# First chunks term by term, GpSimd for x's difference, pool stores on ScalarE's queue, later key round and last-pair steps

**Trace summary.** One profiled execution on the slowest core, in us unless ns is written; L12 is line 12 of the kernel. 1 busy time (PEld: TensorE's weight loads), 2 busy tenths in 40 slices (PEclk: granted clock), 3 DMA queues, 4 the chain that ended last, 5 costly groups with the idle time before them and its releaser, 6 DMA issues.

```text
span 1869.9 us, 39178 instructions
## 1 busy us (share of the span) xinstructions
PE 1823.1 (97%) x15889; PEld 1741.4 (93%) x15889; DVE 1377.9 (74%) x2440; ACT 1028.4 (55%) x2299; POOL 119.9 (6%) x156
## 2 busy tenths in 40 slices
PE   6999999999999999999999999999999989999998
PEld 6999999999999999999999998999999879998886
DVE  7777877878787887868788786777785857886442
ACT  6445446567575766657666675555554434454331
POOL 1100000101010010101001010000000110000000
PEclk9999999999999999999999999999999999999999
DMA  6352365555375554646545365455545755467402
GB/s 190 100 136 69 104 164 154 138 147 157 98 197 144 149 136 137 162 112 185 145 141 157 103 172 140 125 164 151 149 119 181 235 188 146 114 197 285 148 23 90
DMA packets 332133, 273.51 MB, mean 146 GB/s; under 512 B 12841, under 2 KB 283650, under 8 KB 331298
## 3 DMA queue, kind: packets, MB, share of 16 engines
q1 hardware_dynamic: 302528, 201.43, 38.1%
q0 software_dynamic: 12992, 39.57, 7.6%
q10 hardware_dynamic: 16434, 30.00, 4.5%
HBM read 225.22 MB, written 46.79 MB: 145 GB/s over the span
## 4 chain that ended last, share of the span: by engine, by line
PE 74%; DMA 9%; DVE 7%; ACT 6%; issue 3%; POOL 1%; ACTq 0%; DVEq 0%; SPq 0%; POOLq 0%
PE pj L1012 44%; PE pj L971 11%; PE pg L939 10%; PE pj L939 5%; PE pt L939 3%; DVE wl L1883 2%; ACT wh L1324 2%; DMA dec<-in_consts 1%; DMA pool_out_scratch<-g0a 1%; DMA pool_out_scratch<-g0b 1%; DMA pool_out_scratch<-g0c 1%; PE pt L1144 1%; DMA dec<-gate_sum_scratch 1%; DVE raw L1913 1%; ACT ktok L1571 1%
## 5 line engine op out<-in xcount | busy, mean ns | idle before, releaser
L1012 PE MATMUL pj<-xh,wh 128*128 128x256 f32 (+1 forms) x3016 | 874.5, 290 | 11.3 <-DVE wl L1883 6.0
L1012 PE MATMUL pj<-xl,wh 128*128 128x256 f32 (+1 forms) x3016 | 849.4, 282 | 0.0
L1012 PE MATMUL pj<-xh,wl 128*128 128x256 f32 (+1 forms) x3016 | 849.0, 282 | 0.0
L1324 ACT ACTIVATE wh<-raw 128x512 fp32r<-128x512 f32 x882 | 533.7, 626 | 520.4 <-PE pj L1012 161.1
L1883 DVE TENSOR_TENSOR wl<-raw,wh 128x512 fp32r<-128x512 f32 x854 | 574.1, 688 | 302.9 <-ACT wh L1324 288.5
L1012 PEld LDWEIGHTS pj<-xh,wh 128*128 128x128 f32 x3016 | 568.2, 188 | 20.6 <-ACT snap L1324 7.3
L1012 PEld LDWEIGHTS pj<-xl,wh 128*128 128x128 f32 x3016 | 569.2, 189 | 0.9 <-issue 0.7
L1012 PEld LDWEIGHTS pj<-xh,wl 128*128 128x128 f32 x3016 | 568.0, 188 | 0.0
L971 PE MATMUL pj<-xh,wh 128*128 128x260 f32 (+2 forms) x648 | 186.2, 287 | 3.1 <-DVE wl L1883 3.1
L971 PE MATMUL pj<-xh,wl 128*128 128x260 f32 (+2 forms) x648 | 184.1, 284 | 0.0
L971 PE MATMUL pj<-xl,wh 128*128 128x260 f32 (+2 forms) x648 | 183.8, 284 | 0.0
(11 more groups left out here) (325 smaller groups left out, 2252.8 us busy)
## 6 DMA issues: line engine op xcount, KB each, us to landing
raw<-in_w_in SPq DMA_DIRECT2D x224, 512.0 KB, 4.8
head_scratch<-stg ACTq DMA_DIRECT2D x64, 264.0 KB, 3.8
raw<-in_w_dn_out SPq DMA_DIRECT2D x32, 512.0 KB, 5.5
cw_raw<-in_w_o SPq DMA_DIRECT2D x16, 1024.0 KB, 6.5
kq<-head_scratch SPq DMA_DIRECT2D x8, 1056.0 KB, 10.1
gates_scratch<-stg ACTq DMA_DIRECT2D x32, 256.0 KB, 2.0
raw<-in_w_pool_out SPq DMA_DIRECT2D x7, 1024.0 KB, 6.3
tm<-head_scratch SPq DMA_DIRECT2D x8, 528.0 KB, 3.7
```

The costliest lines, as they stand in the source:

```text
L1012: mm = pe.matmul(bank[:, c0:TH], w[:, slot, k, :], xx[what][:, kt, c0:TH], start=opens and one and kt == 0, stop=closes and last and kt == ...
L1324: return act.activation(dst, src, ACT.Copy)
```

**Timings so far.**

| | before |
|---|---|
| median of 3 runs | 1873.58 us |
| profiled execution: time, span | 1871.98 us, 1869.9 us |
| TensorE matmul busy | 1823.1 us, 97% of the span |
| VectorE, ScalarE, GpSimd busy | 74%, 55%, 6% |
| granted TensorE clock, mean | 0.997 |
| `split_lo` (L1883), mean of 854 | 688 ns |
| chain that ended last: TensorE, DMA, VectorE, ScalarE | 74%, 9%, 7%, 6% |

**Reference program.**

```python
def hybrid_layer(h, norm_w, w_in, conv_w, A_log, dt_bias, pool_mix, pool_scale, dn_norm_w, w_pool_out, w_dn_out, w_o):
    xn = rmsnorm(h, norm_w)
    proj = xn @ w_in                      # 528 x 2048 @ 2048 x 14368
    u_pool, z_pool, q, k, v, z_dn, b, a, gate_pool, gate_dn = jnp.split(proj, splits, axis=-1)
    y_pool = causal_multiscale_pool(u_pool, pool_mix, pool_scale) * jax.nn.silu(z_pool)
    y_dn = gated_deltanet_branch(q, k, v, z_dn, b, a, conv_w, A_log, dt_bias, dn_norm_w)   # chunks of 64, 16 heads of 128
    merged = jax.nn.sigmoid(gate_pool) * (y_pool @ w_pool_out) + jax.nn.sigmoid(gate_dn) * (y_dn @ w_dn_out)
    return h + merged @ w_o

def reference(x, meta_tokens, norm_w, ...):
    h = jnp.concatenate([meta, x], axis=1)
    h = hybrid_layer(h, ...)
    return rmsnorm(h[:, N_META:], final_norm_w)
```

**Modification.** Five things change. Pool stores: each of the three gate buffers gets its own store semaphore, the stores are issued from ScalarE's queue two units behind, GpSimd only loads, and `unit_weighed(15)` goes ahead of the first low splits of `DN0`. Key round: the second transposing round of k goes from step G0+1 to G0+3. Last pair: the steps from L0-1 on of the last pair of heads are taken two steps (two chunks) later, the last two in one place. The first eight chunks of block 0 run in pairs, all high-by-high matmuls of both chunks first, then high-by-low, then low-by-high, each term waiting only for its own operands. The difference `fd` = f12 - f11 is made by GpSimd in two halves, not by VectorE, and ScalarE's and VectorE's order of the first splits is changed to suit. The last norm's weights are waited for together with the residual's load.

```diff
-        TOK_ROUNDS = {G0: [("k", i) for i in range(0, 4)], G0 + 1: [("k", i) for i in range(4, 8)],
+        TOK_ROUNDS = {G0: [("k", i) for i in range(0, 4)], G0 + 3: [("k", i) for i in range(4, 8)],
...
+        def stored(n):
+            return unit_stored[unit_gate(n)], 16 * (n // 3) + 16
...
+        def last_steps(h):
+            m = delta_step(h)
+            if m is None or L0 - 1 <= m <= L0:
+                return []
+            return [m] if m < L0 - 1 else [m - 2, m - 1] if 2 * (m + 1) == PAIR_HOOKS else [m - 2]
...
+            def first_products(b, begun, opened, closed, banks):
+                for term in range(3):
+                    for chunk, at_split, factor, bank, half, slot, c0 in begun:
+                        if term == 0:
+                            pe.wait_ge(hi_done, splits(b) + at_split + 1)
+                            pe.wait_ge(x_hi, {1: 1, 2: 3, 3: 5, 5: 7}[factor] + half)
+                        if term == 1 and factor == 1:
+                            pe.wait_ge(x_lo_pool, 1 + half)
+                        if term == 1 and factor > 1:
+                            pe.wait_ge(x_lo, {3: 1, 2: 3, 5: 5}[factor] + half)
+                        if term == 2:
+                            pe.wait_ge(lo_done, splits(b) + at_split + 1)
+                        w, xx = ((wh, xh), (wh, xl), (wl, xh))[term]
+                        for k in range(HK):
+                            mm = pe.matmul(banks[bank][:, c0:TH], w[:, slot, k, :], xx[factor][:, HK * half + k, c0:TH],
+                                           start=chunk in opened and term == 0 and k == 0,
+                                           stop=chunk in closed and term == 2 and k == HK - 1, skip_group_check=True)
+                        if term == 2:
+                            mm.then_inc(pe_chunk, 1)
...
                     if is_first(b) and chunk < 8:
-                        if factor == 1:
-                            pe.wait_ge(x_lo_pool, 1 + half)
-                        else:
-                            pe.wait_ge(x_lo, {3: 1, 2: 3, 5: 5}[factor] + half)
+                        begun.append((chunk, at_split, factor, bank, half, slot, c0))
+                        if chunk % 2 == 1:
+                            first_products(b, begun, opened, closed, banks)
+                            begun = []
+                        continue
...
@@ ScalarE, block 0
             for half in range(2):
                 act.wait_ge(x_f, 16 + half)
                 x_hi_part(3, half, f22)
-            for at in range(2, 4):
-                split_hi(0, 0, at)
-            act.wait_ge(x_sum, 1)
-            x_hi_part(5, 0, fd)
+                split_hi(0, 0, 2 + half)
             act.wait_ge(pe_chunk, 2)
             copy(snap[:, 0, :], bank_a[0][:, 0:TH]).then_inc(snap_done, 1)
-            act.wait_ge(x_sum, 2)
-            x_hi_part(5, 1, fd)
+            for half in range(2):
+                act.wait_ge(x_sum, 1 + half)
+                x_hi_part(5, half, fd)
...
@@ ScalarE, the units
+            def unit_store(n):
+                act.wait_ge(unit_done, n + 1)
+                act.dma_start(pool_d[n * P:(n + 1) * P, :], g0[unit_gate(n)]).then_inc(unit_stored[unit_gate(n)], 16)
...
             for n in range(NUNIT):
+                if n > 1:
+                    unit_store(n - 2)
...
-            for at in range(3):
+            unit_store(NUNIT - 2)
+            for at in range(2):
                 split_hi(DN0, DN0 % 2, at)
+            unit_store(NUNIT - 1)
+            split_hi(DN0, DN0 % 2, 2)
...
@@ VectorE, block 0
             split_lo(0, 0, 0)
             split_lo(0, 0, 1)
-            x_total(fd, f12, f11, ALU.subtract, 0)
+            x_lo_part(3, 0, f22, 5)
             split_lo(0, 0, 2)
-            x_lo_part(3, 0, f22, 5)
+            x_lo_part(3, 1, f22, 6)
             split_lo(0, 0, 3)
-            x_lo_part(3, 1, f22, 6)
             x_lo_part(2, 0, f21, 3)
-            x_total(fd, f12, f11, ALU.subtract, 1)
             x_lo_part(2, 1, f21, 4)
...
@@ VectorE, the units
+            unit_weighed(NUNIT - 1)
             for at in range(2):
                 split_lo(DN0, DN0 % 2, at)
-            unit_weighed(NUNIT - 1)
             s2(DN0, DN0 % 2)
...
@@ GpSimd
+            for half in range(2):
+                rows = slice(HK * half, HK * (half + 1))
+                pool.wait_ge(x_f, 14 + half)
+                pool.tensor_tensor(fd[:, rows, :], f12[:, rows, :], f11[:, rows, :], ALU.subtract).then_inc(x_sum, 1)
...
-            for n in range(NUNIT):
-                pool.wait_ge(unit_done, n + 1)
-                pool.dma_start(pool_d[n * P:(n + 1) * P, :], g0[unit_gate(n)]).then_inc(unit_stored, 16)
-                pool.wait_ge(unit_stored, 16 * n + 16)
-                if n + 3 < NUNIT:
-                    gate_load(n + 3)
+            for n in range(3, NUNIT):
+                pool.wait_ge(*stored(n - 3))
+                gate_load(n)
```

More of the change, by code:

```diff
@@ L533, in build @@
         g0_loaded = [sem(f"g0_loaded{i}") for i in range(3)]
-        unit_done, unit_stored = sem("unit_done"), sem("unit_stored")
+        unit_done, unit_stored = sem("unit_done"), [sem(f"unit_stored{i}") for i in range(3)]
         yd_loaded = [sem("yd_loaded0"), sem("yd_loaded1")]
@@ L541, in build @@
         w_hi, w_lo, w_used, c_done, res_done = sem("w_hi"), sem("w_lo"), sem("w_used"), sem("c_done"), sem("res_done")
-        res_loaded, fnw_loaded, c_ssq = sem("res_loaded"), sem("fnw_loaded"), sem("c_ssq")
+        res_loaded, c_ssq = sem("res_loaded"), sem("c_ssq")
         weighed, scaled_low, scaled_high = sem("weighed"), sem("scaled_low"), sem("scaled_high")
@@ L896, in _ @@
             sp.wait_ge(x_lo, SET_LO + 4 * len(SET_SPLITS))
-            sp.wait_ge(unit_stored, 16 * NUNIT)
+            for n in range(NUNIT - 3, NUNIT):
+                sp.wait_ge(*stored(n))
             load_gated(0)
@@ L921, in _ @@
             sp.wait_ge(add_done, counted(END, "add"))
-            sp.dma_start(fnw[:, :], final_norm_w.unsqueeze(0).broadcast_to([P, D])).then_inc(fnw_loaded, 16)
+            sp.dma_start(fnw[:, :], final_norm_w.unsqueeze(0).broadcast_to([P, D])).then_inc(res_loaded, 16)
             sp.wait_ge(mg_step, KT)
@@ L1263, in last_pair @@
                 def last_pair(h, k=k):
-                    m = delta_step(28 * k + h)
-                    if m is not None:
+                    for m in last_steps(28 * k + h):
                         delta(PAIRS - 1, m)
@@ L1370, in block_acts @@
                         if b == DN0:
-                            act.wait_ge(unit_stored, 16 * NUNIT - 16)
+                            act.wait_ge(*stored(NUNIT - 2))
                         act.wait_ge(add_done, added(b - 3 if b == DN0 + 1 else b - 2, "C11"))
@@ L1376, in block_acts @@
                         if b == DN0:
-                            act.wait_ge(unit_stored, 16 * NUNIT)
+                            act.wait_ge(*stored(NUNIT - 1))
                         need(act, add_done, added(previous(b), "C22"))
@@ L1881, in split_lo @@
                 if (of, at) == (PRE, 1):
-                    dve.wait_ge(unit_stored, 16 * NUNIT - 32)
+                    dve.wait_ge(*stored(NUNIT - 3))
                 tt(wl[:, slot, :, :], raw[:, buffer_of(of, par, what), HK * half:HK * (half + 1), :], wh[:, slot, :, :].bitcast(F32),
@@ L2064, in x_sums @@
                 if b == 0 and t in (5, 6):
-                    dve.wait_ge(x_sum, 1 + t - 5)
+                    dve.wait_ge(x_sum, 2 + t - 5)
                     x_total(f12, f12, f22, ALU.subtract, t - 5)
@@ L2540, in residual @@
                     dve.wait_ge(c_done, n + 1)
-                dve.wait_ge(res_loaded, 32)
+                dve.wait_ge(res_loaded, 48)
                 part = res[:, n, blk * CB:(blk + 1) * CB]
@@ L2547, in weigh @@
                 dve.wait_ge(c_ssq, 4 * blk + n + 1)
-                dve.wait_ge(fnw_loaded, 16)
                 cols = slice(blk * CB, (blk + 1) * CB)
```

**Forecast.** The prediction took TensorE, its matmuls busy 97% of the span, to bound the kernel. Units 4, last pair 2 and key round 1 made 7 us less than 1873.6 us: 1867 us, range 1862.5 to 1871.5 us.

**After the run.** The edit saved 0.79% of the run time.

The changed kernel takes 1860.9 us (median of 5 runs, 1857.25 to 1861.95); the kernel before, now with 5 runs, takes 1875.06 us (1871.11 to 1878.53). The ratio is 0.9921, with a 95% interval of 0.9903 to 0.994. The change saves about 14 us by the medians.

A forecast was written before the change was run, and what follows sets the result against it.

The forecast's parts named there:

- the reading of the units' end: End of the pool units: TensorE waits 3.5 and 1.7 us behind GpSimd's stores; 4 of these 5.2 us expected back.
- the danger at the start: Start: GpSimd's two more halves fall among VectorE's first splits and may hold them up by 4.8 us.
- its term for this round: Second key round: TensorE's wait for key copies, 2.0 us in three places, of which 1 us was expected back.
- The fear that the store waits would hold ScalarE's splits back: Pool units: new ScalarE store waits hold its splits back and halve the gain; part of the about 1874 us case.
- The last pair, 2 us expected: Last pair of heads: two waits for transfers, 1.8 and 1.1 us, in steps moved two chunks later; 2 us expected back.
- The start, 0 expected: First chunks of block 0: 3 us won or 3 us lost held about equally likely, so nothing counted.
- Both mechanisms that the prediction set against each other: Start: term order could win up to 3 us; against it, GpSimd's halves may hold VectorE's splits up by 4.8 us.

**Why the prediction was too small.**

The direction was right, and so were the reading of the units' end and the danger at the start. The total missed: 1867 us was predicted, 7 us less than the 1873.6 us then known, and 1860.9 us measured, 14 us less than the 1875.06 us of the kernel before in five runs. The main cause of the measured outcome is the move of the second key round, with about 8 us: blocks 12 to 40 of the projection, which hold nearly all of the DeltaNet steps, took 805.0 us in the kernel before, 796.4 us in the changed one, 804.5 us with this round alone put back, and 796.9 us with this round alone moved in the kernel before. By the medians the kernel lost 10.6 us in the first of these two experiments and won 6.3 us in the second. The step of the prediction that failed is its term for this round, 1 us where 8 us were to be had: it charged the round with TensorE's wait for the key copies alone, and left out the wait for the snapshot that stood behind these copies in ScalarE's queue. The loss of 2.6 us at the start, counted as nothing, hid part of this miss; that is luck.

- **The key round, 1 us expected, 8 us found.** The prediction took its size from one line, TensorE's wait of 2.0 us in three places for ScalarE's key copies, and allowed half of it. But the four copies, 1.15 us, also stood in ScalarE's queue ahead of a table load (1.28 us), an exponential (1.06 us) and the snapshot of a PSUM bank that TensorE needs before its next product. The round stands once in each of eight blocks, and TensorE waited for that snapshot in each of them: 3.0 us in eight places, a line of the list of TensorE's waits that the prediction did not tie to this round. In one of the eight (block 16), with the copies behind it, the snapshot ended 10.8 us after the block's start instead of 12.2 us, and TensorE did not wait. Leaving the transposes at their old place and only the copies late kept 5.7 of the 7.3 us won in these eight blocks, so it is ScalarE's order that counts most.
- **The recorded idle time is less than the loss.** The idle time recorded before the product behind the snapshot is 0.36 us. By the starts of the products around it TensorE lost more: 0.64 us from one start to the next, where 0.12 us is usual, so 0.52 us. Such a block became 0.64 us shorter. In all, the recorded waits for snapshot and copies add up to 5.0 us, where the blocks that hold the round and those between them became 8.6 us shorter. The profile models the ends of matmuls, and most of the rest stands in it as busy time: TensorE's busy time in these blocks fell by 3.1 us, from 794.2 to 791.1 us, for the same work.
- **The end of the units, 4 us expected, 5.1 us found.** This reading held. (The units are the 16 pieces of the pool output projection.) On GpSimd's queue each load stood behind a store that had to land first, and TensorE waited 3.5 and 1.7 us at the end. With a store semaphore for each buffer, ScalarE's queue for the stores and the last gate product ahead of two low splits, 0.6 us is left. With the stores and this product put back the units and the two blocks behind them took 116.0 us, as against 110.6 us; which of the parts brings how much was not tried. The fear that the store waits would hold ScalarE's splits back came true once, at no cost: ScalarE stood 6.5 us behind the first store's wait, and TensorE waited for none of this.
- **The last pair, 2 us expected, 0.9 us found by the traces.** The 1.8 us wait for one transfer is gone, and 0.9 us of the other is left; the block in which the moved steps began became 2.8 us shorter and the next one 1.7 us longer, since the work itself only moved. Put back in the changed kernel, the steps cost 5 us in one profile, most of it a clock at half (1.2 of 2.4 GHz) for 10 us. So the median worth is not settled.
- **The start, 0 expected, a loss of 2.6 us found.** Both mechanisms that the prediction set against each other are there. TensorE starts its first product 3.8 us earlier (24.24 instead of 28.00 us). But GpSimd's difference keeps VectorE from operations on two SBUF operands: two low splits took 4.15 us beside it and 1.93 us with the difference made by VectorE, and block 0 then ended 2.2 us earlier. The Trainium skill, "SBUF — State Buffer", section "SBUF: two separate sides", says that a VectorE operation with two SBUF inputs and a GpSimd operation that reads SBUF need the same port pair, and that whichever starts first holds it under an exclusive lock for the whole instruction. The trace agrees: VectorE's low part lasted 3.50 us instead of 1.25 us and ended at 33.77 us, about one such operation after GpSimd's at 32.65 us. What the prediction did not see is that the early start wins nothing even without GpSimd's difference: TensorE then began 3.7 us earlier than before, waited 3.7 us in all for low parts, and block 0 (the first block of the projection) ended at 57.2 us, no earlier than the 56.8 us of the kernel before. How long the clock was at half does not decide the loss: in five profiles with the new start that was 3.4 to 10.2 us, and block 0 ended between 58.7 and 59.7 us in all of them. But none of the five was free of it, and with the old start block 0 ended at 56.8 us in one profile (at half for 6.8 us) and at 55.5 us in another (never), so the share of the clock in the loss is not settled.

The terms found, -2.6 + 8.6 + 0.9 + 5.1 us, make the 12.0 us between the two profiled spans. The medians differ by 2 us more, which lies within the scatter of single runs (1871.1 to 1878.5 us for the kernel before).

**What to carry to other kernels.**

ScalarE worked off its queue in order here: four copies, 1.15 us together, put off the snapshot behind them by 1.4 us. So when work is moved off a place, look for the next instruction behind it that the limiting engine waits for, and count that wait too, once for each repetition; the wait for the moved work's own result may be the smaller part. Where a short wait repeats, measure it by the starts of the instructions on both sides, not by the recorded idle time. Before an engine's order is changed so that it can begin earlier, check whether its supplier has any slack: here VectorE was busy without a break in the first chunks, and GpSimd was no free helper for it (4.15 us for two low splits beside it, 1.93 us without).

**What the runs showed of the hardware that was not expected.**

TensorE's granted clock falls to 1.2 GHz, half of its full speed, also in the middle of this dense kernel, at the same few places but not in every execution. Among the last pair's small products and short waits it was at half for 3.4 us in four of the eight profiles, for 10.2 us in one (after a wait of 2.6 us), and not at all in three; in the worst case the block took 41.0 us, where the kernel before, with the same order of steps and no fall, took 37.2 us. At the end of the units it fell for 3.4 us in two of the three profiles that have TensorE's waits of 4 to 5 us there, and in none of those without them. So a wait here could cost more than its length, and the cost varied from one execution to the next.
